# The last norm's scaling of the third token tile on GpSimd, its channel weight applied by ScalarE

## What was changed

ScalarE multiplies the third tile of every finished block by its channel weight, right after it has squared the block. VectorE takes the third tile's reciprocal first and then handles tiles 0 and 1 as before, without scaling the third. GpSimd multiplies the 16 blocks of the third tile by the token factor. The stores take tile 0 and tile 2 in turn and then tile 1.

```diff
@@ scalar_program
             for m in range(16):
                 e.wait_ge(DVE.sem, DVE.at("X", "fin", m))
                 squares("fin", m)
+                e.wait_ge(ACT.sem, ACT.n)
+                e.activation(X[:, m, 694:NT], X[:, m, 694:NT], AF.Copy, scale=prm[:, P_GFIN + m:P_GFIN + m + 1]).then_inc(ACT.sem, ACT.up("Xg", m))
             norm_root("fin")
@@ vector_program
-            for ti, (t0, n) in enumerate(TM):
+            for ti in (2, 0, 1):
+                t0, n = TM[ti]
                 norm_factor("fin", ti)
-                for m in range(16):
+                DVE.note("root", ti)
+                for m in range(16 if ti < 2 else 0):
                     e.scalar_tensor_tensor(X[:, m, t0:t0 + n], X[:, m, t0:t0 + n], prm[:, P_GFIN + m:P_GFIN + m + 1], nsum[:, t0:t0 + n], op0=ALU.mult, op1=ALU.mult).then_inc(DVE.sem, DVE.up("y", ti, m))
@@ gpsimd_program
             for i in range(len(HL)):
                 load_h(i)
+            e.wait_ge(DVE.sem, DVE.at("root", 2))
+            for m in range(16):
+                e.wait_ge(ACT.sem, ACT.at("Xg", m))
+                e.tensor_tensor(X[:, m, 694:NT], X[:, m, 694:NT], nsum[:, 694:NT], ALU.mult).then_inc(POOL.sem, POOL.up("y", m))
@@ sync_program
-            for ti, (t0, n) in enumerate(TM):
-                for m in range(3, 16, 4):
+            for ti, m in [(0, 3), (2, 3), (0, 7), (2, 7), (0, 11), (2, 11), (0, 15), (2, 15), (1, 3), (1, 7), (1, 11), (1, 15)]:
+                t0, n = TM[ti]
+                if ti < 2:
                     e.wait_ge(DVE.sem, DVE.at("y", ti, m))
-                    e.dma_start(out=y_d[:, m - 3:m + 1, t0:t0 + n], in_=X[:, m - 3:m + 1, t0:t0 + n]).then_inc(out_y.sem, out_y.up(by=16))
+                else:
+                    e.wait_ge(POOL.sem, POOL.at("y", m))
+                e.dma_start(out=y_d[:, m - 3:m + 1, t0:t0 + n], in_=X[:, m - 3:m + 1, t0:t0 + n]).then_inc(out_y.sem, out_y.up(by=16))
```

## What the kernel has to compute

```python
def rmsnorm(x, g):
    xf = x.astype(jnp.float32)
    y = xf * lax.rsqrt(jnp.mean(xf * xf, axis=-1, keepdims=True) + EPS) * g.astype(jnp.float32)
    return y.astype(x.dtype)

def block(...):
    ...
    hf = rmsnorm(x, w['g_ffn'])
    x = x + (jnp.square(jax.nn.relu(hf @ w['w_up'])) @ w['w_down']).astype(x.dtype)
    return x, new

y_prompt = rmsnorm(xp, g_final)
y_sample = rmsnorm(xs, g_final)
```

## The kernel as it stood

| | before |
|---|---|
| runs, us | 3331.36, 3333.65, 3644.64 |
| profiled execution, span of the slowest core (5), us | 3348.1 |
| span of core 4, its neighbour, us | 3338.3 |
| span of the shortest core (0), us | 3314.0 |
| TensorE matmul busy | 2382.6 us, 71% |
| VectorE busy | 1085.7 us, 32% |
| ScalarE busy | 740.1 us, 22% |
| GpSimd busy | 164.9 us, 5% |
| last addition of squares to nsum starts, us | 3303.58 |

### Its profile

How to read it: one execution, slowest core, us unless ns; L and a number is a source line. 1 busy time by engine, 2 the same in 40 slices (tenths; PEclk the granted TensorE clock), 3 DMA queues, 4 the chain that set the end, 5 groups by cost and what they waited for, 6 DMA issues and landing times.

```text
span 3348.1 us, 36443 instructions; the slowest of 8 cores (3314.0 to 3348.1 us)
## 1 busy us (share of the span) xinstructions
PE 2382.6 (71%) x13430; PEld 1340.4 (40%) x13430; DVE 1085.7 (32%) x2052; ACT 740.1 (22%) x1209; POOL 164.9 (5%) x293
## 2 busy tenths in 40 slices
PE   2357257755259449354616899869999999999994
PEld 0122133312134123121213566525666666666663
DVE  0056631125540320326261473212322222222235
ACT  0021121115522422425231221112220110200210
POOL 0014200000000000000000000000000000000000
PEclk8655567667569669666858999979999999999997
DMA  9926522110223003002239546895344444444434
GB/s 148 164 88 211 168 68 51 26 26 1 63 88 69 8 1 76 0 17 47 50 127 179 110 73 124 143 172 107 70 73 75 75 76 76 76 76 76 76 64 102
DMA packets 79116, 277.90 MB, mean 83 GB/s; under 512 B 12972, under 2 KB 54700, under 8 KB 56320
## 3 DMA queue, kind: packets, MB, share of 16 engines
q0 software_dynamic: 32528, 198.81, 33.8%
q1 hardware_dynamic: 46416, 76.76, 7.3%
HBM read 443.26 MB, written 31.10 MB: 142 GB/s over the span
## 4 chain that ended last, share of the span: by engine, by line
PE 62%; DVE 15%; DMA 12%; ACT 5%; issue 5%; DVEq 1%; ACTq 0%; POOL 0%; SPq 0%; POOLq 0%
PE ps L913 14%; PE ps L927 14%; PE ps L580 5%; PE ps L683 5%; PE ps L589 4%; PE ps L899 3%; PE ps L747 3%; PE ps L766 3%; DMA ws<-w_in 3%; DVE xc L1586 1%; DMA Ct<-s_C 1%; DVE Ct L1394 1%; DMA ws<-w_mv 1%; DMA o_sC<-Ct 1%; DMA hs<-cv 1%
## 5 line engine op out<-in xcount | busy, mean ns | idle before, releaser
L913 PE MATMUL ps<-hq,hs 128*128 128x347 bf16 (+1 forms) x3072 | 455.3, 312 | 3.9 <-DVE tmp L1802 3.9
L927 PE MATMUL ps<-hG,hs 128*128 128x347 bf16 (+1 forms) x3072 | 453.8, 311 | 0.0
L913 PEld LDWEIGHTS ps<-hq,hs 128*128 128x128 bf16 x3072 | 300.8, 98 | 158.0 <-issue 4.5
L927 PEld LDWEIGHTS ps<-hG,hs 128*128 128x128 bf16 x3072 | 300.4, 98 | 152.7
L1241 ACT ACTIVATE hG<-tmp 128x347 bf16<-128x347 f32 (+1 forms) x192 | 94.6, 493 | 696.7 <-DVE tmp L1802 696.7
L1802 DVE SCALAR_TENSOR_TENSOR tmp<-ps,nsum 128x347 f32<-128x347 f32 (+1 forms) x192 | 99.6, 519 | 345.3 <-PE ps L913 344.4
L580 PE MATMUL ps<-ws,xn 128*128 128x512 bf16 x768 | 184.2, 407 | 1.5 <-DVE C L1534 1.5
L683 PE MATMUL ps<-xn,ws 128*128 128x512 bf16 x768 | 176.7, 395 | 11.1 <-ACT gel L1106 9.3
L1808 DVE TENSOR_TENSOR X<-X,ps 128x347 f32<-128x347 f32 x144 | 74.3, 516 | 265.3 <-PE ps L927 265.3
L766 PE MATMUL ps<-hq,hs 128*128 128x347 bf16 (+1 forms) x768 | 119.2, 318 | 13.3 <-DMA hs<-w_cq 8.7
L747 PE MATMUL ps<-yT,hs 128*128 128x347 bf16 (+1 forms) x768 | 115.5, 314 | 11.3 <-DMA hs<-w_out 11.3
(11 more groups left out here) (383 smaller groups left out, 2772.7 us busy)
## 6 DMA issues: line engine op xcount, KB each, us to landing
ws<-w_in POOLq DMA_DIRECT2D x26, 2048.0 KB, 14.3
hs<-w_up POOLq DMA_DIRECT2D x32, 1024.0 KB, 8.3
hs<-w_down POOLq DMA_DIRECT2D x32, 1024.0 KB, 8.3
Ct<-s_C SPq DMA_DIRECT2D x16, 1024.0 KB, 5.9
o_sC<-Ct SPq DMA_DIRECT2D x16, 1024.0 KB, 5.0
hs<-ck POOLq DMA_DIRECT2D x16, 1024.0 KB, 10.2
hs<-cv POOLq DMA_DIRECT2D x16, 1024.0 KB, 19.8
X<-xT SPq DMA_DIRECT2D x4, 2080.0 KB, 23.7
```

The costliest lines, as they stand in the source:

```text
L913: t = e.matmul(PS[:, b, 0:n], slot[:, c, j * 128:(j + 1) * 128], hq[:, c, t0:t0 + n], start=c == 0, stop=c == 15)
L927: t = e.matmul(PS[:, b, 0:n], slot[:, c, j * 128:(j + 1) * 128], hG[:, c, t0:t0 + n], start=c == 0, stop=c == 15)
```

## A guess before measuring

The prediction took the stores of y behind the last down projection as the bound: 3333.65 + 4.7 us for the later first store, nothing for VectorE's earlier end or ScalarE's work, gives 3338.4 us, range 3329 to 3347.

## On the chip

Change in run time: +0.25%.

| | before | after |
|---|---|---|
| executions | 11 | 11 |
| median, us | 3336.09 | 3346.12 |
| lowest, us | 3331.36 | 3338.59 |
| profiled execution, span of its slowest core, us | 3348.1 (core 5) | 3339.2 (core 3) |

The ratio is 1.0025 with a 95% interval of 1.0015 to 1.0035: 8.3 us slower, with 5.0 to 11.7 us in the interval. That is no change at the 2% bound, and clear of noise.

The account below looks back on a forecast made before the run.

Parts of the forecast that it names:

- Stores, not VectorE, bound this stage: Behind the last down projection: DMA engines are full from the first store to about 3346 us, so their end moves with their start.
- The third tile's reciprocal first delays the first store by 4.7 us: Behind the last root: first store at about 3316.4 us instead of 3311.80, adding 4.7 us to the kernel.
- VectorE ends 5.5 us earlier, with GpSimd beside it at 0.8 us an operation: Last stage: VectorE ends near 3332.7 us, GpSimd near 3325; credited with no gain, as the store queue stays full.
- an operation of over 5 us: GpSimd's two-tensor operation, slow by itself or by contention with VectorE: 3405 us or more; slower by over 2% had chance 0.02.
- ScalarE's 16 extra operations cost nothing: Scalings of the third tile fit in ScalarE's idle 6 us per channel block, adding 0 us.
- The rival at -5.5 us: Last stage: VectorE's traffic, not neighbouring cores, slows stores, so the end follows VectorE's: 3328.1 us; no chance of its own.

## Afterwards

### Why the prediction came out as it did

It forecast 3338.4 us, 4.7 us slower, from a stage bound by the stores of y. The kernel took 0.25% more (0.15 to 0.35%), 8.3 us. The direction, the range and the mechanism, late stores, held; one step, the free running of GpSimd beside VectorE, missed, and the size with it.

**The main cause.** The stage behind the last down projection ends when 8.5 MB of y are stored, and the change lets these stores begin late: the first goes 9.2 us behind the last root instead of 2.4. The stage takes 48.7 us against 40.6 (mean of eight cores of one execution each). About 2 of these 8.1 us are chance. Neighbouring cores slow each other's stores down, and the stage was 0.70 us shorter for each us that the two cores of a pair came to it further apart (32 pairs of eight profiled executions); they came 13.7 us apart in the execution profiled before and 10.9 in the one after. Put at 13.7 us apart, which is called equal distance below, the change costs 6.2 us, give or take 1. Two parts of the change do it: the third tile's reciprocal stands ahead of the first tile's scalings (3.7 of the 6.2 us), and GpSimd's operations slow those scalings down (the other 2.5). With both parts kept but moved behind the first tile's scalings, the stage took 41.2 us.

**"Stores, not VectorE, bound this stage": held.** With the third tile's reciprocal and scalings left out, 10.2 us of VectorE's work, the stage shrank by 1.8 us only. With VectorE's work untouched and only the first four stores held back, so that the first went 10.2 us later, it grew by 9.1 us. The two cores of a pair share what they can store: one alone runs at 350 to 375 GB/s, both together, behind the first microsecond or so, at about 200 each, and in the kernels before and after the queue of the later core never runs dry.

**"The third tile's reciprocal first delays the first store by 4.7 us": held for the store.** With that order alone the first store went exactly 4.7 us later. But the stage grew by 3.1 us, 3.7 at equal distance, not 4.7: not all of a late start is lost. The likely reason, argued and not tested, is that a core that stores alone has gaps in its queue, which a late start fills.

**"VectorE ends 5.5 us earlier, with GpSimd beside it at 0.8 us an operation": the step that failed.** VectorE ended 3.2 us later (31.9 against 28.7 us behind the root). The first tile's 16 scalings took 16.53 us instead of 7.94, and GpSimd's 16 operations 17.57 us, 1.10 us each. GpSimd's share of the work cost VectorE 8.6 us on the first tile to save 7.9 us on the third. The term missing in the sum is this: the first four scalings at 1.03 us put the first store off by 2.0 us more, from 7.2 to 9.2 us behind the root. That and what comes with it cost 2.5 us at equal distance. With GpSimd held back until the fourth scaling, the first store went at 7.2 us again and the stage took 44.4 us at equal distance, the same as with the reciprocals' order changed alone and GpSimd idle (44.3). So the early first scalings are nearly all of it, and the slow ones behind them cost little, since the queue then gets GpSimd's blocks too, two stores every 4.1 us. The prediction had named contention only as a way to an operation of over 5 us; a doubling was already worth about half of the term that it had counted. The forecast of 4.7 is as near as it is partly by luck: it took 1.0 us too much for the order of the reciprocals and left out the 2.5.

**Smaller readings.** The stores' rate in the kernel before goes from 177 to 240 GB/s, and it reaches 350 at 3337.5 us, not at 3336. And GpSimd operations of 5 us would by the prediction's own terms end the kernel at about 3395 us (3312 + 80, five stores of 3.5 us behind them, against an end at 3348.1), not at 3405. Neither enters the sum.

**Contention, by itself.** GpSimd adding up a tile that nobody uses, beside the unchanged first tile, took the scalings from 0.50 to 1.01 us. The Trainium skill, SBUF — State Buffer, section Who interferes with whom, says that a VectorE instruction with two SBUF inputs contends with a GpSimd instruction that reads SBUF, since its second input comes through a read interface that both use. That agrees with this case: the scaling reads X and nsum and doubles in time. The other side of the rule shows too, in the durations of GpSimd's operations in the kernel after (core 3, shortest, median and longest in ns):

```profile
L1865 POOL TENSOR_TENSOR X<-X,nsum x16: 910/1183/1189, 3292.0 to 3308.4; 128x346 f32<-128x346 f32 x16
```

The first three, begun beside a reciprocal of VectorE's, which reads nsum alone, took 0.91 us, and the reciprocal stayed at 2.33 us; the 13 begun beside the scalings took 1.18 or 1.19.

**"ScalarE's 16 extra operations cost nothing": held.** They took 0.59 us each in idle time of 5 to 6 us, and the last ended at 3284.27 us, a microsecond before TensorE began the sums.

**The rival at -5.5 us, a store rate set by VectorE's traffic and an end that follows VectorE's: out.** With the first stores held back, VectorE's end stayed and the stage grew by 9.1 us. With the third tile unscaled, the rate of a core's stores stayed near 200 GB/s for 4 us behind VectorE's end, and it rose as the neighbour finished. In the kernel after, core 2 stored at 360 to 370 GB/s while its VectorE scaled. The rival's premise failed as well, since VectorE didn't end earlier.

**What stays open.** The figures at equal distance rest on one profiled execution of each kernel and on one slope for all; a difference under 1 us between two of them says nothing. So the 2.5 us of GpSimd's part are not split exactly between the first store and the supply behind it. Why the slow supply costs far more when GpSimd stores nothing of its own (7.7 us, with GpSimd on an idle tile) is read from the gaps in the queue and was not tested by itself.

### What to carry to other kernels

Where a stage ends with stores that fill the queue, count what delays the first store and those right behind it; work taken from the engine behind them is worth little (10.2 us off VectorE gave 1.8 here). Moving float32 operations that read two SBUF tensors from VectorE to GpSimd brings no throughput while VectorE does the same: both together did 32 blocks in 17.6 us, and VectorE alone takes 15.9. If such work is moved anyway, put it behind the first releases, or beside operations that read one tensor. And where neighbouring cores store at the same time, look how far apart they arrive before comparing two profiles: here 3 us more or less in that distance were worth 2 us of the stage, nearly as much as the 2.5 us of GpSimd's part.

### What the runs showed of the hardware

- GpSimd and VectorE, each with a float32 operation on two SBUF tensors of 346 or 347 elements per partition, take 1.10 and 1.03 us per operation side by side; VectorE alone takes 0.50. VectorE is as slow when GpSimd works on a tile that VectorE doesn't touch (1.01 us).
- A reciprocal of 347 float32 elements takes 2.33 us with or without GpSimd beside it, as long as nearly five scalings.
- Stores of y in rows of 1.4 KB run at 350 to 375 GB/s on one core alone and at 170 to 240 GB/s on each of a pair, 340 to 450 GB/s together.
- When the second core of a pair begins to store, both run at 310 to 405 GB/s for about 1 us before they fall to about 200 each.
- The stage of the stores was 0.70 us shorter for each us that the two cores of a pair arrived further apart (32 pairs, 5 to 19 us apart).
